# Long convolutions from even and odd tokens on half the waves, with the pairs summed by GpSimd

## What was changed

The tokens are sorted into even and odd ones. The transform of each is taken for 128 of the 256 waves only: `conv_forward` makes two half spectra (even, odd) with 4 matmuls instead of 8, ScalarE copies them out of PSUM (`conv_keep`), and GpSimd adds and subtracts them to get both halves of the waves (`mix_waves`). VectorE multiplies as before, now with both inputs in SBUF. GpSimd sums and parts the product's halves (`mix_sides`), and `conv_back` makes even and odd tokens from 128 waves each, with as many matmuls of half the columns. The filter spectra are made likewise, with half the matmuls, and parted by GpSimd (`mix_filters`). The lists by head change: the third and fourth transforms move from heads 9 and 12 to 8 and 11, `w_in`'s last two blocks from 8 and 10 to 9 and 12.

```diff
--- before.py
+++ after.py
@@ -148,10 +148,10 @@
 TOKEN_BANK = (7, 7, 5, 7)
 FORWARD_BANK = (5, 6, 5, 6)
 BACK_BANK = (5, 6, 5, 5)
-Z_HEAD = (0, 1, 3, 6, 8, 10)
-TOKEN_HEAD = (1, 2, 7, 9)
-FORWARD_HEAD = (2, 5, 9, 12)
-BACK_HEAD = (4, 7, 11, 13)
+Z_HEAD = (0, 1, 3, 6, 9, 12)
+TOKEN_HEAD = (1, 2, 7, 10)
+FORWARD_HEAD = (2, 5, 8, 11)
+BACK_HEAD = (4, 7, 10, 13)
 
 
 def att_blocks(h):
@@ -283,11 +283,14 @@
         b_rows = carve(1024, ROWS_W)
 
         y_k = carve(0, 2, 2, 2, HC)
-        y_dft = carve(4096, 4, 2, T)
+        y_dft = carve(4096, 4, 2, P)
+        z_eo = carve(5120, 2, 2, T)
         y_win = carve(3072, TT, HC)
         y_h = carve(6144, TT, 4, HC)
         y_abs = carve(10240, TT, 4, HC)
         y_sum = carve(14336, 2, TT, HC)
+        z_sd = work[:, :, 512:1024].rearrange("p t (f c) -> p t f c", f=2)
+        y_odd = (carve(5120, 2, HC), work[:, :, 512:1024])
         f_norm = sb("f_norm", [P, 3, 8])
         y_w3 = carve(16384, 4, HC)
         y_w12 = carve(18432, 2, HID)
@@ -690,11 +695,40 @@
                 nc.gpsimd.tensor_tensor(rows, rows, n_mask.unsqueeze(1).broadcast_to([P, 6, GRID_W]), ALU.add
                                         ).then_inc(bias_masked, 1)
 
+            def mix_filters(o):
+
+                pool.wait_ge(hy_act, 14 + 4 * o)
+                nc.gpsimd.tensor_tensor(y_k[:, o, :, 1, :], y_k[:, o, :, 0, :], y_odd[o], ALU.subtract)
+                nc.gpsimd.tensor_tensor(y_k[:, o, :, 0, :], y_k[:, o, :, 0, :], y_odd[o], ALU.add
+                                        ).then_inc(filters_mixed, 1)
+
+            def mix_waves(s):
+
+                pool.wait_ge(conv_kept, s + 1)
+                if s:
+                    pool.wait_ge(conv_t, s)
+                nc.gpsimd.tensor_tensor(z_sd[:, :, 0, :], z_eo[:, :, 0, :], z_eo[:, :, 1, :], ALU.add)
+                nc.gpsimd.tensor_tensor(z_sd[:, :, 1, :], z_eo[:, :, 0, :], z_eo[:, :, 1, :], ALU.subtract
+                                        ).then_inc(waves_mixed, 1)
+
+            def mix_sides(s):
+
+                pool.wait_ge(conv_y, s + 1)
+                nc.gpsimd.tensor_tensor(z_sd[:, :, 0, :], z_y[:, :, 0, :], z_y[:, :, 1, :], ALU.add)
+                nc.gpsimd.tensor_tensor(z_sd[:, :, 1, :], z_y[:, :, 0, :], z_y[:, :, 1, :], ALU.subtract
+                                        ).then_inc(sides_mixed, 1)
+
             nat_bias(0)
             for h in range(NH):
                 if h + 1 < NH:
                     nat_bias(h + 1)
                 nat_masked(h)
+                if h < 2:
+                    mix_filters(h)
+                if h - 2 in FORWARD_HEAD:
+                    mix_waves(FORWARD_HEAD.index(h - 2))
+                if h - 3 in FORWARD_HEAD:
+                    mix_sides(FORWARD_HEAD.index(h - 3))
             load_gate(0, (fm_saved.sem, fm_saved.after("nat", 1)))
             pool.dma_start(f_cs, a["fourier"][:, 0:4, :]).then_inc(aux["fourier_in"], 16)
             pool.dma_start(f_sin, a["fourier"][:, 4, :]).then_inc(aux["fourier_in"], 16)
@@ -1246,11 +1280,8 @@
             def filter_spectrum(i):
 
                 o, part, f = i // 4, i % 4 // 2, i % 2
-                for t in range(TT):
-                    src = y_h[:, t, 2 * o + 1, :] if part else y_sum[:, o, t, :]
-                    last = mm(ps[:, SPECTRUM_BANK[i], :], y_dft[:, part, t, f * P:(f + 1) * P], src,
-                              start=t == 0, stop=t == TT - 1)
-                last.then_inc(hy_pe, 1)
+                src = y_h[:, f, 2 * o + 1, :] if part else y_sum[:, o, f, :]
+                mm(ps[:, SPECTRUM_BANK[i], :], y_dft[:, part, f, :], src, start=True, stop=True).then_inc(hy_pe, 1)
 
             first_block_ffn("x3", "ffn1", between=filter_step, gate_bank=filter_read)
             modulation(1, "ffn1")
@@ -1326,9 +1357,9 @@
                 elif i == 3:
                     pe.wait_ge(conv_out, 2)
                 elif i == 4:
-                    pe.wait_ge(conv_y, 2)
+                    pe.wait_ge(conv_kept, 2)
                 elif i == 5:
-                    pe.wait_ge(tok_saved, 4)
+                    pe.wait_ge(conv_kept, 4)
                 else:
                     pe.wait_ge(proj_saved.sem, proj_saved.after("w_in", 7 + i))
                 columns_256(6 + i, Z_BANK[i])
@@ -1344,34 +1375,34 @@
                 for t in range(TT):
                     for c in range(2):
                         last = nc.tensor.transpose(ps[:, TOKEN_BANK[s], t * T + c * P:t * T + (c + 1) * P],
-                                                   z[:, 2 * half + c, t * P:(t + 1) * P], ident)
+                                                   z[:, 2 * half + c, t:T:2], ident)
                 last.then_inc(transposed.sem, 1)
 
             def conv_forward(s):
 
                 pe.wait_ge(tok_saved, s + 1)
-                pe.wait_ge(proj_saved.sem, proj_saved.after("w_in", (11, 12, 14, 15)[s]))
+                pe.wait_ge(proj_saved.sem, proj_saved.after("w_in", (11, 12, 13, 14)[s]))
                 if s == 2:
                     pe.wait_ge(conv_out, 4)
-                elif s:
-                    pe.wait_ge(conv_y, s)
+                if s:
+                    pe.wait_ge(conv_kept, s)
                 for part in range(2):
-                    for f in range(2):
-                        for t in range(TT):
-                            last = mm(ps[:, FORWARD_BANK[s] + part, f * T:(f + 1) * T],
-                                      y_dft[:, part, t, f * P:(f + 1) * P], z_u[:, t, :], start=t == 0, stop=t == TT - 1)
+                    for t in range(TT):
+                        last = mm(ps[:, FORWARD_BANK[s] + part, t * T:(t + 1) * T], y_dft[:, part, t, :], z_u[:, t, :],
+                                  start=True, stop=True)
                 last.then_inc(conv_f, 1)
 
             def conv_back(s):
 
-                pe.wait_ge(conv_y, s + 1)
+                pe.wait_ge(sides_mixed, s + 1)
                 if s == 3:
                     pe.wait_ge(conv_out, 6)
                 for c in range(2):
-                    for part in range(2):
-                        for f in range(2):
-                            last = mm(ps[:, BACK_BANK[s], c * T:(c + 1) * T], z_y[:, part, f, c * P:(c + 1) * P],
-                                      y_dft[:, 2 + part, f, :], start=part == 0 and f == 0, stop=part == 1 and f == 1)
+                    for t in range(TT):
+                        for part in range(2):
+                            last = mm(ps[:, BACK_BANK[s], c * T + t * P:c * T + (t + 1) * P],
+                                      z_sd[:, part, t, c * P:(c + 1) * P], y_dft[:, 2 + part, t, :],
+                                      start=part == 0, stop=part == 1)
                 last.then_inc(conv_t, 1)
 
             def nat_scores(h, it):
@@ -1977,7 +2008,8 @@
 
                 o, part, f = i // 4, i % 4 // 2, i % 2
                 act.wait_ge(hy_pe, 11 + i + (i > 1))
-                nc.scalar.activation(y_k[:, o, part, f, :], ps[:, SPECTRUM_BANK[i], :], ACT.Copy).then_inc(hy_act, 1)
+                dst = y_odd[o][:, part, :] if f else y_k[:, o, part, 0, :]
+                nc.scalar.activation(dst, ps[:, SPECTRUM_BANK[i], :], ACT.Copy).then_inc(hy_act, 1)
 
             glu("ffn1", 5, True, TT, beside=filter_step)
             root("ln3")
@@ -2042,6 +2074,16 @@
                 nc.scalar.activation(z_u[:, :, :].rearrange("p t c -> p (t c)"), ps[:, TOKEN_BANK[s], :], ACT.Copy
                                      ).then_inc(tok_saved, 1)
 
+            def conv_keep(s):
+
+                act.wait_ge(conv_f, s + 1)
+                if s:
+                    act.wait_ge(conv_y, s)
+                else:
+                    act.wait_ge(filters_mixed, 1)
+                nc.scalar.activation(z_eo[:, :, :, :].rearrange("p k t c -> p k (t c)"),
+                                     ps[:, FORWARD_BANK[s]:FORWARD_BANK[s] + 2, :], ACT.Copy).then_inc(conv_kept, 1)
+
             def conv_high(half):
 
                 act.wait_ge(conv_out, 2 * half + 6)
@@ -2099,6 +2141,8 @@
                     ahead("w_in", 6 + Z_HEAD.index(h - 1))
                 if h in Z_HEAD:
                     z_middle(Z_HEAD.index(h))
+                if h in FORWARD_HEAD:
+                    conv_keep(FORWARD_HEAD.index(h))
                 if h in TOKEN_HEAD:
                     conv_tokens(TOKEN_HEAD.index(h))
                 if h in (12, 14):
@@ -2910,11 +2954,12 @@
             def conv_spectrum(s):
 
                 o, half = s // 2, s % 2
-                dve.wait_ge(conv_f, s + 1)
-                u_re, u_im = (ps[:, FORWARD_BANK[s] + part, :].rearrange("p (f c) -> p f c", f=2) for part in range(2))
+                dve.wait_ge(filters_mixed, o + 1)
+                dve.wait_ge(waves_mixed, s + 1)
+                u_re, u_im = (z_sd[:, part, :, :] for part in range(2))
                 k_re, k_im = (y_k[:, o, part, :, half * T:(half + 1) * T] for part in range(2))
```

(26 more changed lines are left out.)

## What the kernel has to compute

```python
def long_conv(u, k, skip):
    L = u.shape[1]
    u32 = u.astype(jnp.float32)
    U = jnp.fft.rfft(u32, n=2 * L, axis=1)
    K = jnp.fft.rfft(k, axis=0)
    y = jnp.fft.irfft(U * K[None], n=2 * L, axis=1)[:, :L]
    return (y + u32 * skip.astype(jnp.float32)).astype(u.dtype)

def hyena_mixer(z, short_w, short_b, f_w1, f_b1, f_w2, f_b2, f_w3, f_freq, skip):
    L = z.shape[1]
    zp = jnp.pad(z, ((0, 0), (1, 1), (0, 0)))
    z = zp[:, :-2] * short_w[0] + zp[:, 1:-1] * short_w[1] + zp[:, 2:] * short_w[2] + short_b
    v, x1, x2 = jnp.split(z, 3, axis=-1)
    filt = hyena_filters(L, f_w1, f_b1, f_w2, f_b2, f_w3, f_freq)
    y = x1 * long_conv(v, filt[:, 0], skip[0])
    y = x2 * long_conv(y, filt[:, 1], skip[1])
    return y
```

## Where the time went without the edit

| what | value |
|---|---|
| time, median of 3 (lowest, highest) | 2446.96 us (2446.82, 2447.23) |
| profiled execution: span | 2448.3 us (the profiled execution's own time) |
| busy over the span: TensorE, VectorE, ScalarE, GpSimd | 2398.7, 1919.3, 1480.9, 108.7 us |
| filter stage and first w_in block, 930 to 975 us: TensorE busy, VectorE busy, granted clock | 45.00, 33.89 us, 0.89 |
| 1036 to 1062 us, head loop: TensorE, VectorE, ScalarE busy | 24.74, 22.04, 17.80 us |
| 1062 to 1093 us, head loop | 26.73, 24.63, 17.60 us |
| 1093 to 1126 us, head loop; granted clock | 29.85, 29.01, 19.46 us; 0.89 |
| chain that ended last, 1021 to 1123 us | VectorE and ScalarE pieces, no TensorE piece |
| L1655, ScalarE copy of 128x1024, mean | 1059 ns |

### Profiler output for the unedited kernel

The page is one execution under the profiler, slowest core; times in us unless marked ns, Lnnn a source line. Parts: engine busy times, 40 slices in busy tenths (PEclk is TensorE's granted clock), DMA queues, the critical chain, the costliest instruction groups (busy, mean ns, idle before and its releaser), DMA issues.

```text
span 2448.3 us, 35271 instructions
## 1 busy us (share of the span) xinstructions
PE 2398.7 (98%) x12646; PEld 2025.8 (83%) x12646; DVE 1919.3 (78%) x2284; ACT 1480.9 (60%) x1808; POOL 108.7 (4%) x157
## 2 busy tenths in 40 slices
PE   8999999999989999999999999999999999999998
PEld 8787889999977788887788878888888888888886
DVE  6667876555578687487897489999999999999998
ACT  4455443555554444465544368787878787878786
POOL 0000000000010001131110000000000000000000
PEclk9999999999999999999999999999999999999999
DMA  6446765656567653585896269898989899999995
GB/s 257 162 178 222 257 242 182 192 167 165 162 148 278 258 206 101 121 126 167 309 375 240 91 251 372 340 367 339 369 343 365 343 365 347 362 350 358 355 354 231
DMA packets 101809, 637.63 MB, mean 260 GB/s; under 512 B 12282, under 2 KB 13749, under 8 KB 33680
## 3 DMA queue, kind: packets, MB, share of 16 engines
q1 hardware_dynamic: 81216, 561.26, 61.0%
q0 software_dynamic: 20496, 75.01, 12.2%
HBM read 630.65 MB, written 1.14 MB: 258 GB/s over the span
## 4 chain that ended last, share of the span: by engine, by line
PE 90%; DVE 6%; ACT 2%; issue 1%; DMA 0%; DVEq 0%; SPq 0%; ACTq 0%
PE ps L730 27%; PE ps L732 26%; PE ps L731 26%; PE ps L880 1%; DVE w_lo L2250 1%; PE ps L967 1%; PE ps L1109 1%; ACT w_hi L1655 1%; PE ps L1251 1%; PE ps L754 1%; PE ps L1136 1%; PE ps L1120 1%; PE ps L1494 1%; ACT hid L2055 1%; DVE h_lo L2964 1%
## 5 line engine op out<-in xcount | busy, mean ns | idle before, releaser
L2250 DVE TENSOR_TENSOR w_lo<-raw,w_hi 128x1024 fp32r<-128x1024 f32 x721 | 877.0, 1231 | 408.0 <-ACT w_hi L1655 381.7
L1655 ACT ACTIVATE w_hi<-raw 128x1024 fp32r<-128x1024 f32 x721 | 755.6, 1059 | 622.9 <-PE ps L732 616.3
L730 PE MATMUL ps<-w_hi,x_hi 128*128 128x512 f32 (+1 forms) x1936 | 742.3, 383 | 8.5 <-DVE x_lo L2267 4.0
L732 PE MATMUL ps<-w_hi,x_lo 128*128 128x512 f32 (+1 forms) x1936 | 725.8, 375 | 0.0
L731 PE MATMUL ps<-w_lo,x_hi 128*128 128x512 f32 (+1 forms) x1936 | 724.9, 374 | 0.0
L730 PEld LDWEIGHTS ps<-w_hi,x_hi 128*128 128x128 f32 x1936 | 365.3, 189 | 91.8 <-issue 17.8
L732 PEld LDWEIGHTS ps<-w_hi,x_lo 128*128 128x128 f32 x1936 | 365.3, 189 | 67.0
L2250 DVE TENSOR_TENSOR w_lo<-big,w_hi 128x1024 fp32r<-128x1024 f32 x336 | 404.3, 1223 | 19.7
L731 PEld LDWEIGHTS ps<-w_lo,x_hi 128*128 128x128 f32 x1936 | 365.8, 189 | 61.9 <-issue 1.2
L1655 ACT ACTIVATE w_hi<-big 128x1024 fp32r<-128x1024 f32 x336 | 357.8, 1065 | 96.2 <-PE ps L732 96.2
L730 PE MATMUL ps<-w_hi,h_hi 128*128 128x512 f32 x760 | 297.3, 391 | 1.2
(11 more groups left out here) (417 smaller groups left out, 2132.5 us busy)
## 6 DMA issues: line engine op xcount, KB each, us to landing
raw<-in_stream SPq DMA_DIRECT2D x361, 1024.0 KB, 4.8
big<-in_stream SPq DMA_DIRECT2D x168, 1024.0 KB, 4.8
big<-in_w_ada POOLq DMA_DIRECT2D x48, 1024.0 KB, 7.6
big<-bias_rows POOLq DMA_DIRECT2D x16, 384.0 KB, 6.5
n_rows<-in_na_rpb POOLq DMA_DIRECT2D x32, 96.0 KB, 5.9
ln_gb<-in_ln_gain POOLq DMA_DIRECT2D x4, 512.0 KB, 5.7
ln_gb<-in_ln_bias POOLq DMA_DIRECT2D x4, 512.0 KB, 6.9
ln_gb<-gate_rows POOLq DMA_DIRECT2D x4, 512.0 KB, 4.7
```

The source lines that it names most:

```text
L730: mm(dst, lhs[0], rhs[0], start=start, stop=False)
L732: return mm(dst, lhs[1], rhs[0], start=False, stop=stop)
L1655: nc.scalar.activation(w_hi[:, m % SPLIT, :], raw(SLOT_OF[b])[:, h * HALF:(h + 1) * HALF], ACT.Copy).then_inc(hi_ready, 1)
L2250: V.tensor_tensor(w_lo[:, m % SPLIT, :], raw(SLOT_OF[b])[:, h * HALF:(h + 1) * HALF], w_hi[:, m % SPLIT, :].bitcast(F32), ALU.subtract).th ...
```

## On the chip

Run time stayed within half a per cent, up by 0.37%.

The changed kernel took 2459.41 us (median of five runs, 2456.25 to 2460.38) against 2447.23 us for the kernel before in five runs beside it (2446.82 to 2453.40). The ratio is 1.0037, with a 95% interval of 1.0026 to 1.0048: about 9 us slower by the ratio (the two medians lie 12.2 us apart). 2444 us had been predicted, 2438 to 2451.

The account below looks back on a forecast made before the run. The prediction took the filter stage to follow TensorE and the head loop VectorE. It summed 4.5 + 2 - 2 - 1.5 to 3 us faster: 2444 us, range 2438 to 2451.

Parts of the forecast that it names:

- Spectra: Filter stage: half the filter_spectrum records go, 16.6 us to about 8.3; part handed back, 4.5 us of gain counted.
- VectorE's wait for the last `conv_back`: End of head loop: VectorE's 3.50 us wait gets filled by w_in's last block moved to head 12, about 2 us gain.
- The GpSimd step: New GpSimd work before the last conv_back, to be taken off the about 2 us of gain there; no size given.
- ScalarE's copy: Head loop: conv_keep, about 1.06 us four times ahead of the next probabilities; 2 us of it should show as loss.
- 1.4 us estimated for a sum of 512 columns: Head loop: GpSimd add of 512 columns, 2.8 us a pair, lying between heads with a few microseconds of room.
- 1.5 us of collisions: Head loop: conv_spectrum's products on VectorE, now reading SBUF alone, stretch beside GpSimd adds; about 1.5 us lost.
- The slow case that was named: Head loop: TensorE's clock falls in several heads, with GpSimd's collisions costing 10 us: 2453 us; chance of slower 0.20.

## Looking back

### Why the prediction was wrong

**The main cause.** The change made VectorE, which paces the head loop, wait 10.5 us more there, with nearly the same work (102.80 us busy before, 103.43 after); the loop grew from 137.36 to 148.52 us, and against that the halved spectra gave back 2.2 us. That is 9.0 us for the two stretches, beside 9 us by the ratio of the times (1.0037, interval 1.0026 to 1.0048); the spans of the two profiled executions differ by 6.0. The largest single piece is the order of SyncE's queue of transfers. The new dealing moved the fifth `w_in` block of the loop from head 8 to head 9. The split of the first `mix_out` block, in which VectorE makes its low part, follows one head behind it, and the load of the last `mix_out` block needs the buffer that this split frees. The queue issues in the program's order, and behind that load stand the stacked q and k of head 13. Load and stacks went out 6.7 us later, TensorE waited 5.56 us for them, and VectorE 3.43 us for the scores. With the load alone moved behind the stacks of head 13, this wait was gone, the loop was 4.4 us shorter, and the ratio to the kernel before fell to 1.0022 (1.0012 to 1.0031, which overlaps the interval above: by the loop the gain is clear, by the times it is not). The second piece is ScalarE's new copy of the transforms out of PSUM, about 1 us in four heads: with a second copy of each, three of the four heads grew by 1.06 us, and the loop by 2.3 to 3.4.

Of the 11.2 us of the loop that is 4.4 for the queue and 2.3 to 3.4 for the copies; 3.4 to 4.5 are left. No run isolated them, and none had the new lists by head without the new transforms, so the lists and the transforms aren't told apart in them. Where they lie can be read from the kernel with the load moved, against the kernel before: heads 2 to 5 took 2.6 us more, with two of the four copies among them, heads 9 and 10 2.4 us, head 13 0.7, and heads 11 and 12 together 0.5 (16.89 against 16.40). In the changed kernel heads 8 and 11 hold a transform and no split for VectorE, so that it waits there 3.53 and 2.66 us for ScalarE (3.29 in head 5, 1.38 in head 2; before, only head 5 had such a wait, 2.38). These two heads didn't get longer by it (6.03 against 6.08 us, 9.40 against 9.59), but the splits that they lost stand now in others, and those are longer: head 9 took 8.68 us for 7.33 and head 10 9.00 for 7.92.

In a timeline the copy looks like this. ScalarE after, 1062 to 1068 us:

```profile
1063.51 0.71 ACT L2097 ACTIVATE hid<-hid,a_stat 128x512 f32<-128x512 f32 x1
...
1064.21 1.00 ACT L2084 ACTIVATE big<-ps 128x1024 f32<-128x1024 f32 x1
1065.24 0.37 ACT L2113 ACTIVATE work<-ps 32x256 f32<-32x256 f32 x1
...
1066.03 1.09 ACT L2106 ACTIVATE h_hi<-ps 128x512 fp32r<-128x512 f32 x2
```

VectorE in the same stretch:

```profile
1066.65 1.29 DVE L3011 TENSOR_TENSOR h_lo<-ps,h_hi 128x512 fp32r<-128x512 f32 x2 [3.29 <-ACT h_hi L2106]
```

This is head 5. The new copy (L2084) stands between the exponential (L2097) and the probabilities' high parts (L2106), ScalarE works without a gap from the one to the other, and VectorE has nothing else in this head. The head took 5.80 us, against 4.89 before.

Point by point:

- **Spectra, 4.5 us of gain predicted: mis-sized.** Half the matmuls was right, 9.24 us of records in place of 16.57. But the stretch from the first spectrum matmul to the first maximum became only 2.2 us shorter, and with the matmuls issued twice it was 1.6 us longer than with one. On a second chip the old and the new spectra lay 1.2 us apart. Of the 7.3 us by records, 3.2 went into waits of TensorE that the kernel before had none of in that stage: 0.75 us for VectorE, and 2.41 us of the second `w_in` block for ScalarE, whose copies are as many as before. Behind the second of them some matmuls of the block took 0.42 us in place of 0.28; how much of the rest that is, no run isolated.
- **VectorE's wait for the last `conv_back`, 2 us of gain predicted from filling it with the last `w_in` block: the wait went, the gain did not come.** (The GpSimd step that the prediction set against these 2 us isn't in its sum.) The 3.50 us wait is gone and the last `conv_back` takes 1.95 us. But the `w_in` block that was to fill it stands behind the delayed scores in TensorE's order, ran from 1119.36 to 1126.76 us, and VectorE waited for it 3.63 us instead. This step looked at the engines of the rows and not at the queue that feeds them: what a list of heads moves is also the time at which a buffer comes free, and so a load, and all that is queued behind the load. This is the step that failed, and it is the largest error of the sum: 2 us of gain counted, 4.4 us of the loop lost through the queue. With the load moved behind the stacks the gain was still missing (heads 11 to 13 took 25.97 us together, 24.79 before), and the kernel was still slower than before, by a ratio of 1.0022, so the queue alone didn't turn the sign.
- **ScalarE's copy, 2 us of loss predicted out of four copies of about 1.06: too little.** It was taken that half of it would hide. Doubled, it showed its whole length in three heads, 1.06 us in each of heads 2, 5 and 11, and nothing clear in head 8 (6.71 us, against 5.98 and 6.80 in two runs with one copy); the loop grew by 2.3 to 3.4 us, VectorE's waits for ScalarE by 3.0 to 3.8. A likely sign stood in the profile before: VectorE's one wait for the probabilities' high parts, 2.38 us in head 5, shows ScalarE ending such a head.
- **GpSimd, 1.4 us estimated for a sum of 512 columns and 1.5 us of collisions: nearly right.** A sum took 1.26 us, a pair 2.5. VectorE's products that read SBUF twice stretched beside a GpSimd add, 1.46 to 1.52 us for 0.68. The Trainium skill, page "SBUF — State Buffer", section "Who interferes with whom", says that a VectorE instruction with two SBUF inputs and a GpSimd instruction that reads SBUF exclude each other, and that whichever starts first keeps the other waiting; the trace agrees, with the 1.46 us product that starts 0.13 us after a GpSimd add of 1.03 us, and with 0.68 us for the next one. In sum VectorE's busy time in the loop grew by 0.6 us only: its splits took 20.9 us for 24.1 before (pairs of 2.94 to 3.22 us, most of 2.36 after), and what else grew took that up. With the load moved it was 2.5 us more than before (105.26 us). With the sums then cut to two columns per half the loop was 0.95 us shorter, of 144.12. TensorE waited for GpSimd 5.6 us in three places, and VectorE never waited for those matmuls.
- **The slow case that was named, TensorE at a lower clock in the loop and GpSimd's collisions, 2453 us: the right side; how much of it is the clock stays open.** The granted clock in the loop did fall, 0.96 to 0.91. With each transform issued twice, on the kernel with the load moved, the clock was 0.94 against 0.90, and the loop 2.7 us longer, with the same ratio of time (1.0023 against 1.0022); but that run adds work as it raises the clock. In heads 2 to 5 the clock cost nothing: granted 1.00 each in that run and 0.50 to 0.99 with single transforms, they took the same to 0.01 us. The lower level shows in one place that matters, behind the 5.56 us in which TensorE idled for the stacks: matmuls of 0.42 us instead of 0.28 at the start of the `w_in` block. There it follows the wait and does not cause it.

**What stays open.** The load held back in the kernel before gave the same wait, 4.3 us at the scores, and a time 3.3 us longer, but its loop was only 1.0 us longer, because the delay took the place of a wait of 3.5 us that came after it. In the changed kernel that later wait was gone already, which is probably why the delay cost more of its loop. That the time nevertheless rose by 3.3 us isn't explained by the loop. With the load moved and all else of the change the kernel is still 0.22% slower than before, and this goes with the clock: its ten executions took 2450.55 and 2451.91 us at a mean granted clock of 0.988 and 2456.70 to 2460.45 at 0.980 to 0.982, while the kernel before, on the same chip, was always at 0.986 to 0.989 and took 2447.15 to 2452.88. Whether TensorE's longer waits bring the lower clock, or the lower clock adds time of its own, no run separates.

### What to carry to other kernels

When a list of stages is dealt anew, follow the buffers as well as the engines: which split frees which slot, which load waits for it, and what small transfers stand behind that load in the same queue. A load that may have to wait goes behind the transfers that the next step needs, not in front of them. And work taken off an engine that doesn't pace a loop paid nothing here (TensorE's busy time in the loop fell by 8.1 us and the loop grew), while a copy added between two steps of the chain that paces it, 1 us on a ScalarE that was busy 56% of the loop, cost its full length in three heads of four.

### What the runs showed of the hardware

Issues of small transfers right behind a 1 MB load can take longer: the second stack issue behind it took 2.68 us in the changed kernel, and 2.11 us with the load moved, against 0.59 us for most. In the kernel before it took 0.61, so a load in front is not enough for it; what makes the difference wasn't tried.

The granted clock of one and the same stretch varies between executions and perhaps chips: the first 12 us from the first spectrum matmul on, the same program up to there, were granted 0.85 in the changed kernel, 0.50 to 0.52 in three of its variants on a second chip, and 0.72 in one on a third. The runs of the changed kernel and its variants spread over up to 11 us (2450.94 to 2461.90 with the transforms twice, in 10 runs), those of the kernel before on the same chip over less than 6 in 25 (2447.15 to 2452.88). A gain of 2 us in such a stage is seen only from marks that both traces have.
